# Router products from un-normalised turned rows, norm factors folded in, and the layer norm's affine applied to the gathered rows

**Profiler page.** The page is one execution under the profiler, slowest core; times in us unless marked ns, Lnnn a source line. Parts: engine busy times, 40 slices in busy tenths (PEclk is TensorE's granted clock), DMA queues, the critical chain, the costliest instruction groups (busy, mean ns, idle before and its releaser), DMA issues.

```text
span 480.9 us, 6992 instructions
## 1 busy us (share of the span) xinstructions
PE 454.1 (94%) x2823; PEld 315.9 (66%) x2823; DVE 254.9 (53%) x508; ACT 161.8 (34%) x258; POOL 59.6 (12%) x63
## 2 busy tenths in 40 slices
PE   8999999999999999998769999999999999998880
PEld 8889999999999999987644434433454334433330
DVE  6079969988978759995571313222211313122247
ACT  3176474546564793531732001100021101101020
POOL 8775910000000000000710000000000000000000
PEclk9999999999999999999879999999999999999995
DMA  8991555543534349999708999999999999999922
GB/s 251 294 359 60 176 175 175 176 159 101 178 129 163 149 176 334 421 383 370 329 0 269 398 421 422 424 418 420 422 422 418 424 422 420 423 423 421 419 83 87
DMA packets 39147, 140.89 MB, mean 293 GB/s; under 512 B 6680, under 2 KB 10929, under 8 KB 26832
## 3 DMA queue, kind: packets, MB, share of 16 engines
q1 hardware_dynamic: 37856, 138.72, 74.1%
q10 hardware_dynamic: 752, 1.58, 0.9%
q0 software_dynamic: 512, 0.22, 0.3%
HBM read 139.46 MB, written 1.05 MB: 292 GB/s over the span
## 4 chain that ended last, share of the span: by engine, by line
PE 82%; DMA 7%; DVE 6%; SPq 4%; issue 1%; ACT 0%; DVEq 0%
PE bank L1065 19%; PE bank L1311 18%; PE bank L1336 10%; PE bank L972 6%; DMA ring<-in_expert_w_down_dram 6%; SPq L451 4%; PE bank L1202 4%; PE bank L1251 4%; PE bank L943 4%; PE bank L1190 4%; PE bank L1261 3%; PE bank L1182 1%; PE bank L985 1%; PE bank L997 1%; PE bank L1225 1%; DVE stats L1378 1%
## 5 line engine op out<-in xcount | busy, mean ns | idle before, releaser
L1311 PE MATMUL bank<-ring,gates 128*64 128x512 f32 x512 | 114.4, 598 | 2.8 <-DMA ring<-in_expert_w_up_dram 2.6
L1065 PE MATMUL bank<-rounded 128*128 128x256 f32 x768 | 95.0, 284 | 0.0
L1065 PEld LDWEIGHTS bank<-rounded 128*128 128x128 f32 x768 | 92.8, 192 | 0.8 <-issue 0.7
L1311 PEld LDWEIGHTS bank<-ring,gates 128*64 128x64 f32 x512 | 36.1, 138 | 72.4 <-issue 67.6
L1336 PE MATMUL bank<-ring,gates 128*64 128x512 f32 x256 | 57.8, 597 | 0.1
L1842 DVE SCALAR_TENSOR_TENSOR gates<-gates,bank 128x512 f32<-128x512 f32 x8 | 6.0, 748 | 78.8 <-PE bank L1311 78.8
L1475 DVE TENSOR_TENSOR rounded<-ring,rounded 128x1024 fp32r<-128x1024 f32 x32 | 37.0, 1220 | 11.0 <-ACT rounded L699 11.0
L1336 PEld LDWEIGHTS bank<-ring,gates 128*64 128x64 f32 x256 | 17.2, 136 | 33.6 <-issue 29.9
L1853 DVE TENSOR_TENSOR rounded<-bank,rounded 128x512 fp32r<-128x512 f32 x16 | 11.1, 692 | 52.1 <-ACT rounded L889 40.7
L699 ACT ACTIVATE rounded<-ring 128x1024 fp32r<-128x1024 f32 x32 | 31.2, 1057 | 4.5 <-PE bank L972 4.5
L972 PE MATMUL bank<-rounded 128*128 128x256 f32 x240 | 29.6, 284 | 0.0
(11 more groups left out here) (251 smaller groups left out, 555.8 us busy)
## 6 DMA issues: line engine op xcount, KB each, us to landing
ring<-in_expert_w_gate_dram SPq DMA_DIRECT2D x32, 1024.0 KB, 17.2
ring<-in_expert_w_up_dram SPq DMA_DIRECT2D x32, 1024.0 KB, 19.8
ring<-in_expert_w_down_dram SPq DMA_DIRECT2D x32, 1024.0 KB, 20.2
ring<-in_w_in_dram SPq DMA_DIRECT2D x10, 2048.0 KB, 8.0
ring<-in_w_branch_dram SPq DMA_DIRECT2D x2, 2048.0 KB, 8.7
ring<-in_w_out_dram SPq DMA_DIRECT2D x2, 2048.0 KB, 11.0
ring<-in_w_in_dram SPq DMA_DIRECT2D x3, 1024.0 KB, 14.0
ring<-in_w_in_dram SPq DMA_DIRECT2D x1, 1280.0 KB, 9.5
```

What stands on the lines that cost most here:

```text
L1065: last = pe.matmul(bank[:, b, c * T:(c + 1) * T], w[wpart][:, k, at:at + P], hT_part[hpart][:, k, :], start=(k == 0 and hpart == wpart), s ...
L1311: last = pe.matmul(bank[CAP * e:CAP * e + CAP, part // 2, :], xg[:, FC * h + k, c:c + CAP], w[:, e, k * HALF:(k + 1) * HALF], start=(h == ...
```

**Timings so far.**

| what | value |
|---|---|
| median of 3 runs (lowest, highest) | 482.93 us (482.78, 483.42) |
| profiled execution: its own time, its span | 482.65 us, 480.9 us |
| TensorE busy | 454.1 us (94%) |
| VectorE, ScalarE, GpSimd busy | 254.9, 161.8, 59.6 us |
| output projection's last product ends, block 0 / block 1 | 220.2 / 225.6 us |
| TensorE busy from 225.5 to 245.5 us, granted clock | 12.18 of 20.00 us, 0.88 |
| transfers from 225.5 to 245.5, from 245.5 to 256 us | 238, 23 GB/s |
| ScalarE, mean eviction of 128x512 from PSUM (L887) | 598 ns |
| ScalarE, mean pass over 128x1024 (L699) | 1057 ns |
| block 0's eight turns on TensorE (L921) | 1.04 us |

**Task.**

```python
mixed = jnp.sum(g * up, axis=2) @ w_out[l]
h = layer_norm(DEEPNORM_ALPHA * h + mixed, ln1_g[l], ln1_b[l])
moe = hier_moe(h, router_g[l], router_g_b[l], router_e[l], router_e_b[l],
               expert_w_gate[l], expert_w_up[l], expert_w_down[l])
h = layer_norm(DEEPNORM_ALPHA * h + moe, ln2_g[l], ln2_b[l])

def hier_moe(x, rg, rg_b, re, re_b, wg, wu, wd):      # top-1 of 4 groups, then top-2 of its 4 experts
    pg = jax.nn.softmax((t @ rg).astype(jnp.float32) + rg_b, axis=-1)
    pg_top, g_idx = lax.top_k(pg, 1)
    le = ((t @ re).astype(jnp.float32) + re_b).reshape(-1, N_GROUPS, EXPERTS_PER_GROUP)
    ...
    for e in range(N_EXPERTS):
        h = jax.nn.silu(t @ wg[e]) * (t @ wu[e])
        out = out + combine[:, e:e + 1] * (h @ wd[e]).astype(jnp.float32)
```

**Modification.** The residual sum y = alpha*h + mixed is turned without normalising, in halves of four chunks, as soon as it exists, and copied out of PSUM without gain and bias. The router products take the turned rows as the loaded operand and the 20 weight columns (multiplied by the gain once, early) as the moving one, so that logits come out with tokens on the partitions. With r = 1/std and m = mean, logits = r * (y @ gW) - r*m * sum(gW) + (sum(bW) + bias); the sums over the channels come from one product with a matrix of ones. Layer norm 1 is applied to the rows by ScalarE (`layer1`) without gain and bias. Gain and bias are applied per channel when gathered rows leave PSUM. GpSimd makes alpha*(z*g + b) for the residual after the dispatch matrix, from parameters that ScalarE scaled by alpha. Two blocks of output products are reordered around the turns.

```diff
@@ gpsimd
+            for i, name in enumerate(("ln1_g", "ln1_b")):
+                pool.dma_start(gx[:, i, :].rearrange("p (h i) -> p h i", h=2),
+                               a[name][0].rearrange("(h p i) -> p h i", p=P, i=4)).then_inc(s_small, 16)
...
-            pool.wait_ge(s_lnp, 64)
+            pool.wait_ge(m_disp, 1)
+            pool.memset(comb[:, 1, :].bitcast(F32), 0.0).then_inc(m_acc, 2)
+            pool.memset(moe_r[:, moe_at[0] - 2 * D:moe_at[0]].bitcast(F32), 0.0).then_inc(m_ylo, 2)
+            pool.wait_ge(s_lnA, 1)
             for t in range(TB):
-                pool.wait_ge(s_zT, t + 1)
-                affine(t, work, ln1p, s_h1)
-            pool.wait_ge(m_disp, 1)
-            pool.memset(comb[:, 1, :].bitcast(F32), 0.0).then_inc(m_zero, 1)
-            pool.memset(moe_r[:, moe_at[0] - 2 * D:moe_at[0]].bitcast(F32), 0.0).then_inc(m_ylo, 2)
+                pool.wait_ge(s_z1, t + 1)
+                affine(t, acc, ln1p, s_acc)
@@ scalar
+            act.wait_ge(s_lnp, 64)
+            act.activation(lflat, lflat, ACT.Copy, scale=ALPHA).then_inc(s_lnA, 1)
+            def turned_out(t, half):
+                act.wait_ge(s_yT, 2 * t + half + 1)
+                act.activation(yT[:, 4 * half:4 * half + 4, t * P:(t + 1) * P],
+                               bank[:, 2 * t + half, :].rearrange("p (k t) -> p k t", t=P), ACT.Copy)\
+                    .then_inc(s_yTo, 1)
+            def layer1(t):
+                act.wait_ge(s_nmr, t + 1)
+                act.wait_ge(s_yTo, 2 * t + 2)
+                act.activation(work[:, t, :], work[:, t, :], ACT.Identity, bias=mv[:, t, 5:6], scale=mv[:, t, 4:5])\
+                    .then_inc(s_z1, 1)
+                act.wait_ge(s_z1, t + 1)
+                act.activation(part_rows(h1hi, t), by_rows(t), ACT.Copy).then_inc(s_h1hi, 1)
+            turned_out(0, 0)
+            turned_out(0, 1)
             root(0)
-            turned_rows(0, s_zT, 0, "ln1_g", "ln1_b", s_h1Ta)
+            layer1(0)
+            turned_out(1, 0)
+            turned_out(1, 1)
             root(1)
-            turned_rows(0, s_zT, 0, "ln1_g", "ln1_b", s_h1Ta, KC // 2)
-            turned_rows(1, s_zT, 0, "ln1_g", "ln1_b", s_h1Ta)
-            for t in range(TB):
-                act.wait_ge(s_h1, t + 1)
-                act.activation(part_rows(h1hi, t), by_rows(t), ACT.Copy).then_inc(s_h1hi, 1)
-            for t in range(TB):
-                act.activation(acc[:, t, :], work[:, t, :], ACT.Copy, scale=ALPHA).then_inc(m_acc, 1)
+            layer1(1)
...
             def gathered(b):
-                return act.activation(xg[:, 2 * b:2 * b + 2, :].rearrange("p k s -> p (k s)"),
-                                      bank[:, 2 + b % 2, :], ACT.Copy)
+                for k in (2 * b, 2 * b + 1):
+                    last = act.activation(xg[:, k, :], bank[:, 2 + b % 2, (k % 2) * 2 * P:(k % 2 + 1) * 2 * P],
+                                          ACT.Identity, bias=gx[:, 1, k:k + 1], scale=gx[:, 0, k:k + 1])
+                return last
@@ tensor, behind gate(7, 0)
+            pe.wait_ge(s_rsum, 1)
+            pe.wait_ge(s_lg, 4)
+            pe.matmul(bank[:, 5, 0:2 * (NG + NE)], tri[:, 2 * P:3 * P], rsum[:, :, :].rearrange("p a n -> p (a n)"),
+                      start=True, stop=True).then_inc(s_rones, 1)
@@ tensor, output products and router
-            for t in range(TB):
-                for c in range(4, KC):
-                    out_part(c, t)
-            turn_rows(s_z1, 0, s_zT)
-            for t in range(TB):
-                pe.wait_ge(s_h1Ta, t + 2)
-                if t:
-                    pe.wait_ge(s_h1Td, 1)
-                for k in range(KC):
-                    last = pe.matmul(bank[0:NG + NE, 4 + t, 0:P], rw[:, k, :], hT[:, k, t * P:(t + 1) * P],
-                                     start=(k == 0), stop=(k == KC - 1))
-                last.then_inc(s_rtT, 1)
-...
+            def turn_half(t, half):
+                pe.wait_ge(s_y1, 2 * t + half + 1)
+                for k in range(4 * half, 4 * half + 4):
+                    last = pe.transpose(bank[:, 2 * t + half, k % 4 * P:(k % 4 + 1) * P],
+                                        work[:, t, k * P:(k + 1) * P], ident[:, :])
+                last.then_inc(s_yT, 1)
+            def route(t):
+                for k in range(KC):
+                    if k % 4 == 0:
+                        pe.wait_ge(s_yTo, 2 * t + k // 4 + 1)
+                    last = pe.matmul(bank[:, 4 + t, 0:NG + NE], yT[:, k, t * P:(t + 1) * P], rw[:, k, :],
+                                     start=(k == 0), stop=(k == KC - 1))
+                last.then_inc(s_rt, 1)
+            for c in range(4, KC):
+                out_part(c, 0)
+            for c in range(4, 6):
+                out_part(c, 1)
+            pe.wait_ge(s_mixp, KC)
+            turn_half(0, 0)
+            turn_half(0, 1)
+            for c in range(6, KC):
+                out_part(c, 1)
+            turn_half(1, 0)
+            route(0)
+            turn_half(1, 1)
+            route(1)
             stay_warm(7, 24)
@@ vector, behind the convolution's normalising
+            link(dve.tensor_tensor(rb1, rw[:, :, :], b1, ALU.mult))
+            link(dve.tensor_tensor(rw[:, :, :], rw[:, :, :], g1, ALU.mult))
+            dve.tensor_reduce(rsum[:, 0, :], rw[:, :, :].rearrange("p k n -> p n k"), AX.X, ALU.add)
+            dve.tensor_reduce(rsum[:, 1, :], rb1.rearrange("p k n -> p n k"), AX.X, ALU.add).then_inc(s_rsum, 1)
             for q in range(NB - 1):
                 branch_weights_rest(0, q)
+            dve.wait_ge(s_rones, 1)
+            dve.tensor_copy(rterm[:, 0, :], bank[:, 5, 0:NG + NE])
+            dve.tensor_tensor(rterm[:, 1, :], bank[:, 5, NG + NE:2 * (NG + NE)], rbias[:, :], ALU.add)\
+                .then_inc(s_rterm, 1)
@@ vector, layer norm 1 and router
             for t in range(TB):
+                residual(t, 0)
+                residual(t, 1)
                 for j in range(2):
-                    residual(t, j)
+                    dve.wait_ge(s_y1, 2 * t + j + 1)
                     half_stats(t, work[:, t, j * HALF:(j + 1) * HALF], j)
                 row_var(t, 2)
                 inverse_std(t)
-                normalise(t, work[:, t, :], work[:, t, :]).then_inc(s_z1, 1)
-            turned_rows(1, s_zT, 0, "ln1_g", "ln1_b", s_h1Td)
-            for t in range(TB):
-                dve.wait_ge(s_rtT, t + 1)
-                dve.tensor_copy(lgT[0:NG + NE, t * P:(t + 1) * P], bank[0:NG + NE, 4 + t, 0:P]).then_inc(s_rtTo, 1)
+                dve.scalar_tensor_tensor(out=mv[:, t, 5:6], in0=mv[:, t, 0:1], scalar=-1.0, in1=mv[:, t, 4:5],
+                                         op0=ALU.mult, op1=ALU.mult).then_inc(s_nmr, 1)
+                dve.wait_ge(s_nmr, t + 1)
+                link(dve.scalar_tensor_tensor(out=lgq[:, t, :], in0=rterm[:, 0, :], scalar=mv[:, t, 5:6],
+                                              in1=rterm[:, 1, :], op0=ALU.mult, op1=ALU.add))
...
             layer1_rest(0)
-            dve.wait_ge(s_rt, 1)
+            for t in range(TB):
+                dve.wait_ge(s_rt, t + 1)
+                link(dve.scalar_tensor_tensor(out=lg[:, t, :], in0=bank[:, 4 + t, 0:NG + NE],
+                                              scalar=mv[:, t, 4:5], in1=lgq[:, t, :], op0=ALU.mult, op1=ALU.add))
```

More of the change, by code:

```diff
@@ L162, in hybrid_trunk_kernel @@
         rw = sb("rw", [P, KC, NG + NE])
+        rsum = sb("rsum", [P, 2, NG + NE])
+        rterm = sb("rterm", [P, 2, NG + NE])
+        gx = sb("gx", [P, 2, KC])
         poolw = sb("poolw", [P, 2, DH])
@@ L194, in hybrid_trunk_kernel @@
         mv = sb("mv", [P, TB, 6])
-        lgT = early(2, [T])
+        lgq = early(2, [TB, NG + NE])
         lg = early(2, [TB, NG + NE])
@@ L202, in hybrid_trunk_kernel @@
         rankp = early(2, [PASSES * GROUPS + 1, TB, 4])
+        yT = xg
         wpair = early(2, [PASSES * PAIRS + 1, TB, 2])
@@ L317, in hybrid_trunk_kernel @@
         s_o = sem("output_projected")
-        s_y1 = sem("residual_added")
-        s_z1 = sem("layer1_normalised")
[L320 to L326, removed]
+        s_rsum = sem("router_columns_summed")
+        s_rones = sem("router_sums_spread_in_psum")
+        s_rterm = sem("router_terms_ready")
+        s_y1 = sem("residual_half_added")
+        s_yT = sem("residual_half_turned")
+        s_yTo = sem("residual_half_turned_out")
+        s_nmr = sem("layer1_scale_and_shift_ready")
+        s_rt = sem("router_products_in_psum")
+        s_z1 = sem("layer1_normalised")
+        s_acc = sem("scaled_layer1_output_ready")
+        s_lnA = sem("layer1_params_scaled")
         s_re = sem("router_exp_argument")
@@ L335, in hybrid_trunk_kernel @@
         s_h1lo = sem("layer1_output_rest_rounded")
-        m_zero = sem("first_merge_operands_cleared")
         m_disp = sem("dispatch_ready")
@@ L520, in _ @@
                         load_pairs(sp.snap(again * 2 + half), half, 0)
-            sp.wait_ge(s_h1, TB)
```

(41 more changed lines are left out.)

**Effect.** Change in run time: +0.33%.

The changed kernel took 484.48 us (median of 22 runs, 482.83 to 486.43); the kernel before took 482.86 us in its 22 runs on the same chips (481.92 to 483.74). The ratio is 1.0033 with a 95% interval of 1.0023 to 1.0042: slower by about 1.6 us, where 3.6 us less was forecast. The profiled execution took 483.24 us with a span of 481.5 us, 0.6 us more than the span before, so it is one of the quicker executions of this kernel. In the profiles, a granted clock of 1.00 is TensorE's upper level (2.4 GHz) and 0.50 its lower one (1.2 GHz); a value between is a stretch with some of each.

A forecast was written before the change was run, and what follows sets the result against it. The prediction took TensorE and the weight stream together as the bound, with the serial stretch from output projection to first gather setting the end. It summed 482.9 - 4.6 + 1.0 = 479.3 us, range 477.3 to 481.0.

The forecast's parts named there:

- router stage: Between output projection and first gather: products need only the unnormalised residual, so selection starts 4.6 us earlier.
- gate stage: TensorE waits for VectorE's four small weight-sum operations (1.2 us), after normalising ends at 173.6 us: about 1.0 us lost.
- the forecast's way to a slower kernel: Expert loop: affine evictions and GpSimd work stretch eight pairs by 0.5 us each, 483.3 us; chances 0.06 within 0.2%, 0.04 slower.
- The turn under the last output products: Output projection's end: block 0's residual is turned there, eight turns of 1.0 us among products ending at 226.6 us.
- the square-root table load inside the chain: Router stage: a 1.28 us load, formerly in idle time at 211.14 us, now stands behind the turned evictions.
- the order of ScalarE's work: Router stage: block 0's root about 226, normalising and rounding until 229.8, block 1's evictions and root until 231.3, factors until 231.9.
- The frame: Expert loop entry: TensorE and weight transfers both resume earlier by whatever the router stage loses, so that serial stretch sets the end.

**Why the prediction was wrong.**

The forecast was 479.3 us, 3.6 us faster; the change made the kernel 1.6 us slower (484.48 us, ratio 1.0033, interval 1.0023 to 1.0042).

**The main cause.** The change moves the making of the residual, alpha*(z*g + b), to GpSimd, directly after the dispatch matrix: four passes over 128x1024, 2.34 to 2.38 us each, from 245.1 to 254.7 us. In the same 10 us VectorE works out the weights of the first expert pair in a chain of operations of about 0.2 us. Those operations last until the GpSimd pass beside them ends: one on 128x8 took 2.04 us in place of 0.17, one on 128x32 took 2.38 us in place of 0.19. TensorE, which transposes and multiplies with these weights at the start of the first expert pair, waited 3.10 us for them and 0.46 us for a chunk of gathered rows that VectorE evicted late. With only the GpSimd passes held back until VectorE had finished this chain, the changed kernel took 479.26 us, with neither wait left; with only the passes put at that place in the kernel before, it rose from 482.68 to 487.33 us. By the ratios to the kernel before, removing the overlap gave 5.0 us (1.0033 to 0.9929) and adding it cost 4.3 us (1.0089), the way the cause demands.

**The step that failed.** The sum of the forecast (router stage 4.6 us shorter, gate stage 1.0 us longer) had no term for GpSimd's four passes: it put them at nothing without a reason. GpSimd did have idle time there, but VectorE, on whose chain the first pair hangs, had not. Only the forecast's way to a slower kernel named GpSimd's work, spread with the loop's evictions as 0.5 us over each of eight pairs, 4.0 us in all. That size is near the loss, but by luck, for the loss acts once, at the first pair: the changed kernel enters the loop 2.5 us ahead (gather at 243.02 against 245.56 us) and starts the first pair's down products 0.49 us behind (269.93 against 269.44 us), and the span ends 0.6 us behind. The second gather, at 250.22 against 253.72 us, was even 3.50 us ahead, so 4.0 us were lost within one pair; at the last transfer, behind the other seven, the changed kernel is still 0.59 us behind (430.79 against 430.20 us). The last 1.0 us of that lead is not shown to be a gain of the change: from the first gather to the second TensorE was busy throughout and took 7.20 us at a granted clock of 0.76, against 8.16 us at 0.66 before, and the kernel before with only the passes added took 7.09 us at 0.77.

**The router stage: mechanism right, size near.** The router stage turns the rows before they are normalised, makes the logits from them and picks the experts. The forecast was that selection starts 4.6 us earlier, measured from the output projection. The output projection starts 1.84 us later in the chain (206.30 against 204.46 us) and selection 2.53 us earlier (236.62 against 239.15 us), which makes 4.4 us. The output projection's last product ends at 228.99 us and block 1's root starts at 233.25 us, against 226.6 us and before 231.3 us in the forecast; most of that is the later start. The turn under the last output products, the square-root table load inside the chain (226.95 us, 1.28 us long) and the order of ScalarE's work came out as forecast. The Trainium skill, "ScalarE: Activation LUTs", section "What ACT_TABLE_LOAD costs", puts the load at about 1283 ns and adds about 1380 ns of drain. The load agrees with 1.28 us here; the drain does not show, as the root starts at 228.25 us, 1.32 us after the evictions end at 226.93 us.

**The gate stage: mechanism right, size too small.** TensorE was to lose 1.0 us waiting for VectorE's sums of the router weights. The first branch product stands 1.84 us later in the chain. About 0.4 us of that is not of the change: the convolution's first turn starts at 168.18 against 167.75 us, and the difference goes back to the first 9 us, where VectorE's first normalising took 1.09 us against 0.81. The kernel before with only the passes added, whose program is the same up to there, has it too (168.17 us). Of the rest, 0.97 us is the wait itself and about 0.4 us the product with the ones, which the forecast left out: 1.4 us where 1.0 us stood in the sum. With this product moved behind the last gate products, the branch products began 1.27 us earlier and the kernel took 482.26 us, ratio 0.9999 (0.9985 to 1.0013) to the kernel before.

**The frame was right, to within 0.7 us.** The forecast held that what the entry to the expert loop wins or loses moves the end by as much, since TensorE and the stream of weights restart with it. Against the kernel before, the lead or lag at the first pair's down products and at the last down-weight transfer differ by 0.1 to 0.7 us in the five profiled kernels. Holding the GpSimd passes back moved the last down-weight transfer from 430.79 to 426.78 us and the span from 481.5 to 477.5 us. With both losses taken away the kernel took 478.21 us (ratio 0.9911, interval 0.9895 to 0.9926), 1.1 us under the 479.3 us of the forecast. That it comes out so near is in part luck: in its profiled execution the stretch from the first gather to the second took 7.18 us against 8.16 us before, 1.0 us that no term of the forecast had and that the clock gave.

**What stays open.** The changed kernel spread over 3.6 us (482.83 to 486.43), twice as wide as the kernel before, and its slowest run had the lowest mean granted clock (0.968, against 0.977 of its quickest). The granted clock can fall behind the gap that the passes make: it was 0.66 in the 5 us from 255 us on in the changed kernel with the ones product moved (about 1.0 us of its lead lost), and 0.72 in the 5 us from 260 us on in the kernel before with the passes added (1.7 us lost). In the profiled execution of the changed kernel, one of its quicker ones, it was 1.00 from 250 to 260 us. This would explain why holding the passes back gave about 5 us in the medians and 4.0 us in the profiled spans; how often the changed kernel loses clock there, and why it did not in its profiled execution, stays open.

**What to carry to other kernels.**

When work moves to an engine that is idle, look at what its neighbour does in the same microseconds: four two-input GpSimd passes beside a serial chain of tiny two-input VectorE operations turned four of these, of about 0.2 us each, into waits of 2.0 to 2.4 us for the end of a pass. The same passes were free 9 us later, once VectorE's chain was done and its next work was far off: with them there the changed kernel took 479.26 us in place of 484.48. A change that shortens a stage should be followed to the first thing that the next stage needs, since a gain of 2.5 us at the door was lost within one pair behind it.

**What the runs showed of the hardware.**

- A GpSimd pass with two inputs over 128x1024 f32 took 2.34 to 2.41 us beside VectorE's small operations and 2.35 to 2.36 us where VectorE was idle for nearly all of it: GpSimd lost next to nothing, and VectorE paid for the overlap. It is not always so: in the kernel before, a pass that began at 229.70 us, while a VectorE `tensor_scalar` over 128x1024 ran until 230.18 us, took 2.70 us. Operations of VectorE with two SBUF inputs were held (2.04 to 2.38 us for 0.17 to 0.19); a reciprocal with one input that started at 245.20 us, inside a pass, took its usual 0.22 us. But a `tensor_scalar` over 128x8 with one input that began at 243.86 us, inside GpSimd's memset of 128x2048 (until 245.14 us), took 1.31 us and ended at 245.17 us; before the change the same operation took 1.25 us beside the same memset. Which property of it lets it be held was not tested.
- The Trainium skill, "GPSIMD Engine Reference", section "Specifications", says that GpSimd shares its SBUF interfaces with VectorE, with contention for VectorE instructions that have two SBUF inputs or use a 2-port mode. By that statement the trace agrees: beside the passes the held operations are the two-input ones. How long one is held, here until the pass beside it ends, is measured by these runs.
- After a gap of 3.08 us in TensorE's work, the granted clock was 0.72 in the 5 us from 260 us on, with TensorE busy all that time, and 1.00 in the next 5 us, in the kernel before with the passes added. In the changed kernel with the ones product moved, it was 0.66 in the 5 us from 255 us on after a gap of 3.21 us, again with TensorE busy all that time; in the changed kernel itself it was 1.00 after a gap of 3.10 us.
